# Regrouping the prefix state and moving the memory projections into the recurrence of a hybrid decoder layer

**Profiler page.** One profiled execution on the slowest core, in us unless ns is written; L12 is line 12 of the kernel. 1 busy time (PEld: TensorE's weight loads), 2 busy tenths in 40 slices (PEclk: granted clock), 3 DMA queues, 4 the chain that ended last, 5 costly groups with the idle time before them and its releaser, 6 DMA issues.

```text
span 2167.7 us, 34517 instructions; the slowest of 8 cores (2154.7 to 2167.7 us)
## 1 busy us (share of the span) xinstructions
PE 2005.7 (93%) x13830; PEld 1292.0 (60%) x13836; DVE 943.2 (44%) x1424; ACT 476.8 (22%) x777; POOL 333.3 (15%) x315
## 2 busy tenths in 40 slices
PE   4797998899999999899978999999999999999995
PEld 2565877555665656455544666666666666666653
DVE  4644311345663322344745544334434433434337
ACT  4434211222321321211154112102102101112033
POOL 1120000001111000000013212102102101122037
PEclk9898999999999999999999999999999999999998
DMA  9523775786435647999954443343343443443425
GB/s 259 137 71 61 147 138 100 173 207 153 80 54 142 167 84 137 155 163 157 169 89 86 78 78 65 72 78 64 73 78 64 74 78 62 75 78 61 90 40 166
DMA packets 47661, 233.29 MB, mean 108 GB/s; under 512 B 5088, under 2 KB 11792, under 8 KB 28688
## 3 DMA queue, kind: packets, MB, share of 16 engines
q0 software_dynamic: 26448, 170.37, 45.4%
q1 hardware_dynamic: 21056, 60.71, 8.5%
HBM read 378.47 MB, written 22.96 MB: 185 GB/s over the span
## 4 chain that ended last, share of the span: by engine, by line
PE 79%; DMA 10%; DVE 4%; issue 3%; ACT 2%; POOL 1%; SPq 0%; DVEq 0%; ACTq 0%; POOLq 0%
PE pa L427 44%; PE pb L427 31%; DMA s_ws<-w_xo 2%; PE pc L427 2%; DMA s_ws<-w_xv 2%; PE pd L427 2%; DMA s_stg<-x_all 2%; DMA s_ws<-w_xq 2%; DMA s_s0b<-state_gla 1%; DVE s_RH L1408 1%; POOL s_accg L1933 1%; DMA o_mv<-s_ostg 1%; DVE s_RH L1414 1%; DMA s_ws<-w_xk 1%; DVE s_xTp L1411 0%
## 5 line engine op out<-in xcount | busy, mean ns | idle before, releaser
L427 PE MATMUL pa<-s_RA,s_ws 128*128 128x364 bf16 x4400 | 713.7, 320 | 22.3 <-DMA s_ws<-w_xq 5.9
L427 PEld LDWEIGHTS pa<-s_RA,s_ws 128*128 128x128 bf16 x4400 | 425.8, 97 | 279.8 <-issue 34.4
L427 PE MATMUL pb<-s_RA,s_ws 128*128 128x364 bf16 x2352 | 380.4, 317 | 5.2 <-DVE s_gs L1411 2.3
L427 PE MATMUL pa<-s_RB,s_ws 128*128 128x364 bf16 (+2 forms) x2016 | 326.0, 317 | 8.1 <-DVE s_RH L1408 5.1
L427 PEld LDWEIGHTS pb<-s_RA,s_ws 128*128 128x128 bf16 x2352 | 227.8, 97 | 142.2 <-issue 7.7
L427 PEld LDWEIGHTS pa<-s_RB,s_ws 128*128 128x128 bf16 x2016 | 194.6, 97 | 127.0 <-issue 12.6
L427 PE MATMUL pb<-s_RB,s_ws 128*128 128x364 bf16 (+2 forms) x1536 | 251.7, 318 | 10.2 <-DVE s_RH L1408 5.6
L1408 DVE TENSOR_TENSOR s_RH<-pa,s_RH 128x364 f32<-128x364 f32 (+3 forms) x224 | 161.4, 725 | 134.3 <-PE pa L427 124.4
L427 PEld LDWEIGHTS pb<-s_RB,s_ws 128*128 128x128 bf16 x1536 | 148.8, 97 | 100.8 <-issue 13.7
L1408 DVE TENSOR_TENSOR s_gs<-pb,s_rstdf 128x1092 f32<-128x1092 f32 x43 | 55.7, 1296 | 261.3 <-PE pb L427 261.3
L1414 DVE SCALAR_TENSOR_TENSOR s_cc<-s_gs,s_cf,s_cc 128x1027 f32<-128x1027 f32 (+3 forms) x176 | 125.2, 771 | 68.5 <-ACT s_cc L1372 68.2
(11 more groups left out here) (415 smaller groups left out, 1731.1 us busy)
## 6 DMA issues: line engine op xcount, KB each, us to landing
s_ws<-w_fgu POOLq DMA_DIRECT2D x44, 1024.0 KB, 8.0
s_ws<-w_fd POOLq DMA_DIRECT2D x22, 1024.0 KB, 7.9
s_ws<-cache_mem_k POOLq DMA_DIRECT2D x14, 1024.0 KB, 11.1
s_ws<-w_conv POOLq DMA_DIRECT2D x24, 512.0 KB, 6.9
s_ws<-cache_mem_v POOLq DMA_DIRECT2D x12, 1024.0 KB, 13.6
s_RH<-x_all SPq DMA_DIRECT2D x16, 546.0 KB, 25.2
s_ws<-w_xk POOLq DMA_DIRECT2D x8, 1024.0 KB, 10.8
s_ws<-w_xv POOLq DMA_DIRECT2D x8, 1024.0 KB, 9.2
```

Source lines behind the costliest of these rows:

```text
L427: return pe.matmul(out, lhsT=lhsT, rhs=rhs, start=first, stop=last, skip_group_check=True)
```

**Old kernel.**

| | before |
|---|---|
| time, median of 3 | 2175.89 us (2175.36 to 2177.76) |
| time of the profiled execution | 2168.71 us |
| its span on the slowest core | 2167.7 us (cores: 2154.7 to 2167.7) |
| TensorE busy | 2005.7 us, 93% |
| VectorE, ScalarE, GpSimd busy | 943.2, 476.8, 333.3 us |
| granted TensorE clock, cores | 0.974 to 0.976 |
| bytes moved by DMA | 233.29 MB, mean 108 GB/s |

**Reference program.**

```python
def mixer(xn, conv_prev, s0, w_in, ...):
    proj = xn @ w_in
    bg, cg, vc, q, k, v, r, g1 = [proj[..., offs[i]:offs[i + 1]] for i in range(len(SIZES_IN))]
    yc, conv_new = causal_conv(cg * vc, conv_prev, conv_w)
    conv_out = bg * yc
    z = g1 @ w_gate2 + b_gate
    logf = log_sigmoid(z) / GLA_TAU
    # S_t = diag(f_t) S_{t-1} + k_t^T v_t,  o_t = q_t S_t   (4 heads, dk 128, dv 256)
    o, s_new = gla_chunked(q, k, v, logf, s0)
    o = rmsnorm(o, gla_norm) * silu(r)
    return concatenate([conv_out, o]) @ w_out, conv_new, s_new

def layer(x, ..., mem, ...):
    mk = rmsnorm(mem) @ w_xk            # memory projections, 256 memory tokens, outputs too
    mv = rmsnorm(mem) @ w_xv
    h = x + mixer(rmsnorm(x), ...)
    h = h + cross_attn(rmsnorm(h), mk, mv, w_xq, w_xo)
    return h + conv_ffn(rmsnorm(h), ...)
```

**Patch.** The value projection of the earlier tokens is gone. The weighted keys of all four heads are multiplied with the token-major x of these tokens (`pe_G`, with a new input x_tok of 128 x 16384), and the product with w_v (`pe_Spre`), for which w_v of head 0 is loaded a second time; 1/rms of these tokens enters squared at the keys. All 16 memory projections become filler steps of the recurrence (`mixed`, `MEM_AT`) and their inputs are prepared at the end of the head. Every slab has one unit (512 KB). k and q of all heads come before the earlier tokens; the adding of squares is apart from the scaling of the earlier tokens (`dve_accp`); the gates alternate between two buffers. The states' loads start in the head, and the memory outputs are sent by ScalarE's queue from one buffer.

```diff
+MEM_AT = [7, 15, 23, 31, 38, 43, 48, 53, 58, 63, 68, 73, 78, 83, 88, 91]
...
+    x_tok = din("x_tok", [128, KC * 1024])
...
-    khp = place_at("khp", [128, 8, 128], BF16, Xo)
-    vp = place_at("vp", [128, 8, 256], BF16, Xo + 2048)
+    khp = place_at("khp", [128, 8, 512], BF16, Xo)
+    XT = [place_at("XT0", [128, 8, 1024], BF16, Eo), place_at("XT1", [128, 8, 1024], BF16, RBo + 18560)]
+    Gt = place_at("Gt", [128, 8, 2, 512], BF16, Eo)
+    ostg = place_at("ostg", [128, 2, 256], F32, OFF["khTq"])
...
+    for key in (('k', 1), ('q', 0), ('q', 1), ('k', 2), ('q', 2), ('k', 3), ('q', 3)):
+        slab(key, (w_k if key[0] == 'k' else w_q)[key[1]], KC, 128)
+    slab_v(('v', 1), w_v[1])
+    slab_v(('v', 2), w_v[2])
+    slab_v(('v', 'again'), w_v[0])
+    slab_v(('v', 3), w_v[3])
+    for n in range(96):
...
+        if n + 1 in MEM_AT:
+            slab_mem(MEM_AT.index(n + 1))
...
+    def pe_G(c):
+        bk = turn('G', c)
+        if c == 0:
+            for h in range(4):
+                pe.wait_ge(*at('khp', h))
+        if c % 4 == 0:
+            pe.wait_ge(*at('xt', c // 4))
+        for t, (a, n) in enumerate(TILESP):
+            i_ = mm(bk[:, :], XT[c // 8][0:n, c % 8, t * 128:(t + 1) * 128], khp[0:n, t, :], t == 0, t == 7)
+        i_.then_inc(*up('pe_head', ('G', c)))
...
-        for t, (a, n) in enumerate(TILESP):
-            i_ = mm(bk[:, 0:256], khp[0:n, t, :], vp[0:n, t, :], t == 0, t == 7)
+        for c in range(KC):
+            i_ = mm(bk[:, 0:256], Gt[:, c % 8, c // 8, h * 128:(h + 1) * 128], wv(c), c == 0, c == KC - 1)
...
     def pe_heads():
...
+        for h in (1, 2):
+            pe.wait_ge(*at('slab', index['k', h]))
+            wk.append(slab_tile(('k', h)))
+            pe_fm(wk[h], RA, C3, ('kt', h))
+            pe_qmain(h)
+            pe_gate(h + 1, 'm', g1T, NT)
...
-        pe_v(wv0, xTp, TILESP, 0, 'p', 0, 8, ('v', 0))
...
+        pe_fm(wk[2], xTp, C3P, ('kp', 2), ('k', 2))
+        pe_khT(1)
+        pe_fm(wk[3], xTp, C3P, ('kp', 3), ('k', 3))
+        wv = halves('v', 1)
+        pe_v(wv, 1, 0, 2)
+        pe_khT(2)
+        pe_v(wv, 1, 2, 4)
+        pe_khT(3)
+        pe_v(wv, 1, 4, 6)
+        for c in range(KC):
+            pe_G(c)
+        pe_v(wv, 1, 6, 9)
+        pe_Spre(1, 1)
...
+        pe_Spre(0, 'again')
+        wv = halves('v', 3)
+        pe_v(wv, 3, 0, 9)
+        pe_Spre(3, 3)
+
+    def mixed(steps, memory):
+        for n, _ in enumerate(steps):
+            yield
+            if n + 1 in MEM_AT:
+                memory(MEM_AT.index(n + 1), (n + 2) % 3)
+                yield
...
-        steps = pe_filling()
+        steps = mixed(pe_filling(), pe_mem)
...
+    gbuf = [scr[0], scr[3]]
...
+    spre = [scr[0][:, 0:NP], scr[3][:, 0:NP]]
...
+        pool_rows(0)
+        pool_rows(1)
+        pool_accp(13, 15)
+        pool_load(('k', 2))
+        pool.wait_ge(*at('kp', 3, 2))
+        pool_rows(2)
+        pool_rows(3)
...
+        sp.wait_ge(*at('kp', 3, 2))
+        for q in range(8):
+            if q == 4:
+                sp_state(0)
+                sp_state(1)
+            if q >= 4:
+                sp.wait_ge(*at('memT', 2 * q - 8))
+                sp.wait_ge(*at('memT', 2 * q - 7))
...
+        sp_state(2)
+        sp_state(3)
```

More of the change, by code:

```diff
@@ L270, in write_program @@
     khm = [Bs["khm0"], Bs["khm1"]]
-    s0b = [place_at("s0b%d" % i, [128, 4, 256], F32, o) for i, o in enumerate([Xo, Xo + 4096, RBo + 8736, RBo + 8736 + 4096 + 128])]
+    s0b = [place_at("s0b%d" % i, [128, 4, 256], F32, o) for i, o in enumerate([RBo, RBo + 4384, RBo + 8736, RBo + 13120])]
     DS = [pb[:, 2, 0:256], pb[:, 2, 256:512], pd[:, 0:256], pd[:, 256:512]]
@@ L299, in slab, with slab_v, slab_mem @@
         slabs.append((key, src, shape))
[L301 to L308, removed]
-    slab(('k', 0), w_k[0], KC, 128)
[L311 to L330, removed]
+    def slab_v(key, src):
+        for u in range(2):
+            slab((*key, u), src[:, u * 2048:(u + 1) * 2048], 8, 256)
+    def slab_mem(c):
+        if c >= 8:
+            slab_v(('mem', c), w_xv[c - 8])
+        else:
+            for j in range(2):
+                slab(('mem', c, j), w_xk[2 * c + j], KC, 128)
+    slab(('k', 0), w_k[0], KC, 128)
+    slab_v(('v', 0), w_v[0])
+    for key in (('k', 1), ('q', 0), ('q', 1), ('k', 2), ('q', 2), ('k', 3), ('q', 3)):
[5 more added lines that the diff above has]
+    for n in range(96):
+        if n < 24 and n % 3 == 0:
+            slab(('r', n // 3), w_r[n // 3], KC, 128)
+        elif n >= 24 and n % 3 == 0:
+            j, u = divmod(n // 3 - 8, 3)
             slab(('conv', j, u), w_conv[j][:, u * KC * 128:(u + 1) * KC * 128], KC, 128)
+        if n + 1 in MEM_AT:
+            slab_mem(MEM_AT.index(n + 1))
     for j in range(8):
@@ L427, in mm, with halves @@
         return pe.matmul(out, lhsT=lhsT, rhs=rhs, start=first, stop=last, skip_group_check=True)
+    def halves(*key):
+        t = [slab_tile((*key, u)) for u in range(2)]
+        return lambda k: t[k // 8][:, k % 8, :]
     def pe_start():
-        wk, wv = slab_tile(('k', 0)), slab_tile(('v', 0))
+        wk, wv = slab_tile(('k', 0)), halves('v', 0)
         for b in range(6):
@@ L470, in pe_rcols, with pe_v @@
         i_.then_inc(*up('pe_head', (tag,)))
-    def pe_v(wv, xT, tiles, h, kind, a, b, key=None):
+    def pe_v(wv, h, a, b, last=False):
         for p in range(a, b, 2):
-            bk = turn('v', h, kind, p)
-            for i, (c, n) in enumerate(tiles[p:min(p + 2, b)]):
+            bk = turn('v', h, 'm', p)
+            for i, (c, n) in enumerate(TILES[p:min(p + 2, b)]):
                 for k in range(KC):
-                    i_ = mm(bk[0:n, i * 256:(i + 1) * 256], xT[:, k, c:c + n], wv[:, k, :], k == 0, k == KC - 1)
-            i_.then_inc(*up('pe_head', ('v', h, kind, p), *([done_with(key)] if key and p + 2 >= b else [])))
+                    if h > 0 and p + i == 0 and k % 8 == 0:
+                        pe.wait_ge(*at('slab', index['v', h, k // 8]))
+                    i_ = mm(bk[0:n, i * 256:(i + 1) * 256], RA[:, k, c:c + n], wv(k), k == 0, k == KC - 1)
+            i_.then_inc(*up('pe_head', ('v', h, 'm', p), *([done_with(('v', h, 0)), done_with(('v', h, 1))] if last and p + 2 >= b else [])))
     def pe_gate(h, kind, gT, n):
@@ new lines, in pe_Spre @@
+    def pe_Spre(h, name):
+        wv = halves('v', name)
+        bk = turn('Spre', h)
+        pe.wait_ge(*at('slab', index['v', name, 0]))
+        pe.wait_ge(*at('slab', index['v', name, 1]))
+        pe.wait_ge(*at('free', 'G', 14))
+        pe.wait_ge(*at('free', 'G', 15))
+        for c in range(KC):
+            i_ = mm(bk[:, 0:256], Gt[:, c % 8, c // 8, h * 128:(h + 1) * 128], wv(c), c == 0, c == KC - 1)
+        i_.then_inc(*up('pe_head', ('Spre', h), done_with(('v', name, 0)), done_with(('v', name, 1))))
@@ new lines, in pe_mem @@
+    def pe_mem(c, own):
+        b3 = claim([own], 'mem', c).rearrange("p (j m) -> p j m", j=2)
+        if c < 8:
+            for j in range(2):
+                w = slab_tile(('mem', c, j))
+                pe.wait_ge(*at('slab', index['mem', c, j]))
+                for k in range(KC):
+                    i_ = mm(b3[:, j, :], w[:, k, :], memT[k], k == 0, k == KC - 1)
+                i_.then_inc(*up('pe_gla', *([('mem', c)] if j else []), done_with(('mem', c, j))))
+        else:
+            w = halves('mem', c)
+            for j in range(2):
+                for k in range(KC):
+                    if j == 0 and k % 8 == 0:
+                        pe.wait_ge(*at('slab', index['mem', c, k // 8]))
+                    i_ = mm(b3[:, j, :], memT[k][:, j * 128:(j + 1) * 128], w(k), k == 0, k == KC - 1)
+            i_.then_inc(*up('pe_gla', ('mem', c), done_with(('mem', c, 0)), done_with(('mem', c, 1))))
@@ L549, in pe_heads @@
         pe_start()
-        wv0, wk0 = slab_tile(('v', 0)), slab_tile(('k', 0))
+        wv, wk = halves('v', 0), [slab_tile(('k', 0))]
         pe_sums('rs', [acc0], C3, [7, 6], 'pe_head', [('acc0', 15)])
-        pe_v(wv0, RA, TILES, 0, 'm', 5, 7)
+        pe_v(wv, 0, 5, 7)
         pe_rcols('rcm', rstd, TILES, ('rstd', 2))
@@ L555, in pe_heads @@
         rot[0] = 0
-        pe_v(wv0, RA, TILES, 0, 'm', 7, 9)
-        pe_v(wv0, RA, TILES, 0, 'm', 0, 1)
+        pe_v(wv, 0, 7, 9)
+        pe_v(wv, 0, 0, 1, True)
+        pe_gate(1, 'm', g1T, NT)
         pe_qmain(0)
[L559 to L565, removed]
+        for h in (1, 2):
[4 more added lines that the diff above has]
+            pe_gate(h + 1, 'm', g1T, NT)
+        pe.wait_ge(*at('slab', index['k', 3]))
+        wk.append(slab_tile(('k', 3)))
+        pe_fm(wk[3], RA, C3, ('kt', 3))
         bg = turn('g1p')
@@ L571, in pe_heads @@
         i_.then_inc(*up('pe_head', ('g1p',)))
[L572 to L580, removed]
         bs = [ROT[rot[0] % 8], ROT[(rot[0] + 1) % 8]]
@@ L583, in pe_heads @@
         pe_sums('rsp', accp, C3P, bs, 'pe_head', [('accp', 14), ('accp', 15)])
-        kp_mm(1)
```

(260 more changed lines are left out.)

305 lines of the change are left out of this document (75 added, 230 removed).

**Predicted.** TensorE, busy in 93% of the span, was taken to bound the kernel. The sum was 2176 - 27 (saved work) - 15 (late weights) + 10 (new waits) = 2144 us, range 2120 to 2174 us, faster 0.80.

**Outcome.** Change in run time: -0.99%.

The kernel became faster by about 1%: 2155.18 us (median of 4 runs, 2151.81 to 2158.21) against 2175.89 us (median of 3, 2175.36 to 2177.76), 20.7 us less. The ratio is 0.9901 (95% interval 0.9885 to 0.9918). A fourth run of the kernel before took 2379.92 us in a slower state of the chip, in which the cores of one die get a lower clock, and such runs stand in no ratio here. The forecast was 2144 us, in a range of 2120 to 2174.

What follows compares the result with a forecast made beforehand.

Steps and rivals of the forecast that it cites:

- The saved work lies on the path, 27 us: Head: TensorE loses about 61 us of value projections, gains about 30 and 4 us of products; net 27 us less, all on the path.
- The memory projections move 61 us from head to recurrence: Sixteen memory projections, 512 matmuls of 256 columns, only move: about 61 us leave the head and lengthen the recurrence as much.
- 15 us of late weights come back in the head: Head: the memory projections met late weights there, with waits of 16.3, 8.0 and 7.6 us; moving them regains 15 us.
- 10 us of new waits at the states: Recurrence: 16 MB of weights load beside the states, where the DMA share comes near 1; 10 us of new waits.
- The strongest way to a slower kernel: Recurrence and head: states and memory weights fill the DMA queues, steps wait, tokens come late; 2223 us at worst; slower 0.14.
- its price of 64 us: Recurrence, in the slower case: 64 us added because each of 16 projections waits for its slabs some 4 us.
- The 4 us per projection: Recurrence, in the slower case: each of the 16 memory projections waits some 4 us for its weight slabs.
- half of the way: The slower case coming only by half, put at 2190 us, against 2223 us at worst.
- late by 10 us: Head, in the slower case: the late halves of x_tok stall the new product of keys and tokens by 10 us.

**Why the prediction was right.**

The main cause of the gain is work taken from TensorE. The value projections of the earlier tokens went, 512 matmuls of 256 columns, and a product of keys and tokens that costs about half came for them. With the 512 matmuls put back as pure work the head took 54.2 us longer and the kernel about 55 us (46 and 64 in two runs). The new product and the extra terms of the last one cost 27.6 + 3.8 us by their rows, which leaves 23 us, and the busy time of TensorE fell by 24.8 us from 2005.7 us. With the old amount of work and everything else as changed, the kernel was no faster than before (ratio 1.0037, 1.0000 to 1.0074).

- **The saved work lies on the path, 27 us.** Right; 23 us. The term was a little mis-sized by the price of one matmul: the forecast divided the busy time of two groups by their counts, 0.119 us, where a matmul of 256 columns put back cost 0.106 us and one of 512 columns in the new product 0.216 us.
- **The memory projections move 61 us from head to recurrence.** Right. With none of them among the states, so that TensorE waited no longer there than before, the recurrence took 60 us more than before.
- **15 us of late weights come back in the head.** About right by the stages: the head lost 97 us, of which 23 + 60 is work, so 14 came back. More than that went: on the slowest cores the waits for w_v and the memory weights fell from 36 to 3 us. But waits for keys and queries came (13 us together), and the wait for the sum of squares of the memory tokens, whose second half is loaded only when the first has been read, grew from 5.9 to 10.4 us. No run tested this share alone.
- **10 us of new waits at the states.** The mechanism, memory weights beside the loads of the sample states, was right and the size a little low. By core, state loads landed in 9.1 to 11.3 us (medians) instead of 5.7 to 6.8, TensorE's wait for them rose from 4.8 to 18.0 us (medians), and with the projections moved behind the states the recurrence became 13 us shorter. In that stretch GpSimd's queue, with the weights, took 51.6% of the DMA engines' time instead of 37.9%, and the queue of the memory outputs 2.1%; no run separated the two. The loads come from two queues, SyncE's for states and GpSimd's for weights, and yet one slowed the other. The Trainium skill bears on this in "DMA: Bandwidth & Descriptors", section "Issuing engines are not separate DMA queues": transfers run on the same 16 engines and interleave, whichever engine started them. This trace agrees, with 11.3 against 5.9 us on the slowest cores.
- **Missing in the sum: 7 us at the start of the mix stage.** The forecast followed the moved weights only to the end of the recurrence. The last projections now stand at its very end, the output weights come 12 us ahead of their use instead of 52, and x for the residual sum, held behind the convolution's last output in SyncE's program order, lands among them; the DMA engines were full there (share 1.00). With x alone issued some 63 us earlier TensorE's wait for the residual sum fell from 8.6 to 1.8 us (slowest cores) and the stage from 164.4 to 159.4 us; before it was 157.3.

The forecast sum was -27 - 15 + 10 = -32; the terms as measured by stage are -23 - 14 + 13 + 7 = -17, beside 20.7 us less in the times; medians of stages need not add up to the time of the slowest core. All four differences go the same way, and the term left out is the largest. The strongest way to a slower kernel, states and weights that fill the queues, did happen, at a fifth of its price of 64 us: behind the states TensorE idled only 7 of 212 us, so the fillers had room there. The 4 us per projection in that price stand in no row, and half of the way would have been 2186 us, not 2190. The tokens for the new product, which that way had late by 10 us, were not late: its 128 matmuls ran without a pause. Most of what was given back was avoidable. With the sixteen projections placed behind the states the kernel took 2131.58 us, 0.9814 of before instead of 0.9901.

**What to carry to other kernels.**

Work removed from the engine that is full paid in full here, and it was removed by taking two products in another order, which is worth looking for elsewhere. Work moved as a filler paid only where its weights found room: place fillers by the bytes they bring, away from stretches whose short steps wait for their own loads. Follow the moved bytes past the stage they are moved into, as far as the first use of the next stage's data.

**What the runs showed that was not expected.**

The lateness of the sixteen state loads also went with a lower clock: at the states TensorE idled 22 of 137 us and was granted 0.91 of its clock, against 0.97 before and 0.98 with the projections moved behind. A share between the two levels, 1.2 and 2.4 GHz, is a mean over the stretch: it was 0.86 from 400 to 450 us, where TensorE had been waiting for states, and 1.00 from 600 to 650 us, where it had not. What this cost in time was not measured.

Crowded loads spread the cores: their spans lay within 13 us before, 22 after, and 10 with the projections behind the states. After, the wait for the states ran from 10.0 to 22.5 us by core, and the core with the longest wait had the longest span. The slowest core sets the time, so the spread counts: in the profiled executions the eight cores' median span fell by 20.4 us and the slowest core's by only 10.6.
